# A second product that nobody reads, between the two phases of the inverse's combination

## The edit

Between the two phases of `combine_pe`, in every pair, TensorE gets one more full product that nobody reads. It has the shape and operands of the one at L3045, and writes bank 2, which phase two overwrites. Ahead of it stands a wait for "key squares" of the next pair ("head gate" in the last pair), the wait that already stands ahead of phase two; the old one stays too. Nothing is removed.

```diff
+COMBINE_IDLE = 2
+
+
 def combine_pe(k, p):
 ...
     mm.then_inc(*k.says(PE, "half product", p, 1))
+    pe.wait_ge(*(k.when("key squares", p + 1) if p + 1 < RT else k.when("head gate", p)))
+    pe.matmul(k.ps[:, COMBINE_IDLE, :], k.H[:, 0, 0:P], k.H[:, 0, TC:TA], start=True, stop=True)
     pe.wait_ge(*k.when("spread", p, 1))
     pe.wait_ge(*(k.when("key squares", p + 1) if p + 1 < RT else k.when("head gate", p)))
     for u in range(NU):
         if u % 15 == 0:
             pe.wait_ge(*k.when("half product kept", p, u // 15))
```

## What the kernel has to compute

```python
def step(s, inp):
    r_t, w_t, k_t, v_t, kk_t, b_t = inp
    sa = jnp.einsum('bhij,bhj->bhi', s, kk_t)
    s = s * w_t[:, :, None, :] - sa[..., None] * b_t[:, :, None, :] + v_t[..., None] * k_t[:, :, None, :]
    return s, jnp.einsum('bhij,bhj->bhi', s, r_t)
```

## The kernel as it stood

| | |
|---|---|
| median of 3 runs | 2407.52 us (2406.55 to 2408.95) |
| the profiled execution | 2408.53 us |
| its span, first to last instruction | 2407.2 us |
| outside the span | 1.3 us |
| mean granted TensorE clock | 0.987 of full |
| TensorE busy (matmul) | 2287.7 us, 95% |
| VectorE / ScalarE / GpSimd busy | 72% / 27% / 10% |

### One profiled run, no edit

The page is one execution under the profiler, slowest core; times in us unless marked ns, Lnnn a source line. Parts: engine busy times, 40 slices in busy tenths (PEclk is TensorE's granted clock), DMA queues, the critical chain, the costliest instruction groups (busy, mean ns, idle before and its releaser), DMA issues.

```text
span 2407.2 us, 40169 instructions
## 1 busy us (share of the span) xinstructions
PE 2287.7 (95%) x17226; PEld 1706.8 (71%) x17226; DVE 1734.0 (72%) x2926; ACT 641.1 (27%) x1327; POOL 236.0 (10%) x261
## 2 busy tenths in 40 slices
PE   7999989999997999999999999999998998999998
PEld 3586558888884788888855676766766754768975
DVE  3786477887899888878947869798797226765443
ACT  1324341111002311111033344544544412111111
POOL 2000000201441002024500000000000000000000
PEclk9999999999999999999999999999999899999999
DMA  8132435544542233343213101010010031222102
GB/s 341 71 122 97 144 109 173 173 165 162 177 130 80 88 131 120 133 148 133 106 64 120 39 20 38 5 37 22 21 36 3 20 120 70 70 70 71 36 18 105
DMA packets 43905, 227.95 MB, mean 95 GB/s; under 512 B 4752, under 2 KB 6928, under 8 KB 27600
## 3 DMA queue, kind: packets, MB, share of 16 engines
q1 hardware_dynamic: 23136, 140.56, 16.2%
q0 software_dynamic: 20016, 82.72, 10.0%
q10 hardware_dynamic: 576, 2.11, 0.3%
HBM read 219.07 MB, written 6.29 MB: 94 GB/s over the span
## 4 chain that ended last, share of the span: by engine, by line
PE 84%; DVE 11%; ACT 2%; issue 2%; DMA 1%; POOL 0%; ACTq 0%; DVEq 0%; POOLq 0%
PE ps L689 21%; PE ps L2346 10%; PE ps L911 8%; PE ps L3409 6%; PE ps L3598 3%; PE ps L2124 3%; PE ps L1045 3%; PE ps L461 2%; PE ps L1744 2%; PE ps L2365 2%; PE ps L3793 2%; PE ps L2356 2%; PE ps L3070 1%; PE ps L3035 1%; PE ps L3058 1%
## 5 line engine op out<-in xcount | busy, mean ns | idle before, releaser
L2346 PE MATMUL ps<-H,ring 128*128 128x256 f32 (+1 forms) x832 | 271.4, 487 | 5.4 <-ACT LW L2565 2.6
L689 PE MATMUL ps<-right_sums,left_sums 128*128 128x256 f32 x1056 | 242.8, 379 | 2.7 <-DVE left_sums L669 2.7
L2346 PEld LDWEIGHTS ps<-H,ring 128*128 128x128 f32 x832 | 157.4, 190 | 112.9 <-issue 92.8
L689 PEld LDWEIGHTS ps<-right_sums,left_sums 128*128 128x128 f32 x1056 | 200.5, 190 | 30.6 <-DVE left_sums L669 3.5
L689 PE MATMUL ps<-H,ring 128*128 128x256 f32 x704 | 165.5, 387 | 11.3 <-ACT H L632 11.3
L689 PEld LDWEIGHTS ps<-H,ring 128*128 128x128 f32 x704 | 135.7, 194 | 34.2 <-issue 11.5
L911 PE MATMUL ps<-G,ring 128*128 128x256 f32 x704 | 159.8, 379 | 0.0
L911 PEld LDWEIGHTS ps<-G,ring 128*128 128x128 f32 x704 | 133.8, 190 | 18.2
L381 POOL DMA_DIRECT2D ada_late<-ada_rest x104 | 55.9, 538 | 686.3 <-DVE mod L361 371.3
L756 ACT ACTIVATE C<-U,params_sb 128x512 f32<-128x512 f32 x44 | 35.8, 814 | 316.3 <-DVE U L781 316.3
L689 PE MATMUL ps<-H,left_sums 128*128 128x256 f32 x352 | 87.7, 390 | 0.0
(11 more groups left out here) (639 smaller groups left out, 4941.7 us busy)
## 6 DMA issues: line engine op xcount, KB each, us to landing
ada_late<-ada_rest POOLq DMA_DIRECT2D x104, 512.0 KB, 3.8
ring<-w_up SPq DMA_DIRECT2D x44, 1024.0 KB, 4.8
ring<-w_down SPq DMA_DIRECT2D x16, 1024.0 KB, 4.8
ring<-od_in SPq DMA_DIRECT2D x16, 1024.0 KB, 4.9
ring<-ev_in SPq DMA_DIRECT2D x15, 1024.0 KB, 4.7
ada_early<-ada_rest POOLq DMA_DIRECT2D x24, 512.0 KB, 4.8
ada_first_sb<-ada_first SPq DMA_DIRECT2D x7, 1024.0 KB, 16.5
ring<-ab_in SPq DMA_DIRECT2D x7, 1024.0 KB, 5.8
```

The lines of the kernel that those rows point to most:

```text
L689: return pe.matmul(product(k, n, j), lhsT[:, i, :], rhs[:, i, :], start=(i == 0), stop=(i == 3))
L2346: mm = pe.matmul(k.ps[:, bank + b, 0:tn], wv[:, kk, (i % 2) * P:(i % 2 + 1) * P], k.H[:, kk, t0:t0 + tn], start=(kk == 0), stop=(kk == DT ...
```

## On the chip

New time over old: 1.0022, so close to no change.

The changed kernel took 2415.32 us (median of 13 runs, 2410.57 to 2420.23), the kernel before in runs beside it 2408.95 us (13 runs, 2406.13 to 2416.08). The ratio is 1.0022, with a 95% interval of 1.0013 to 1.0031, so +3.1 to +7.5 us. Each kernel's runs lie up to 10 us apart, far more than the 2.4 us of the first three runs of before.

The account below looks back on a forecast made before the run. The prediction took TensorE, busy for 95% of the span, as the bound, with the new product on its path. 5.3 us (pairs 0 to 4) + 2.2 (pair 5) = 7.5, so 2407.5 + 7.5 = 2415.0 us; 8-in-10 range 2409.1 to 2417.7.

Parts of the forecast that it names:

- nothing is waited for there: Between phase one and phase two: ScalarE's `ZH` copy ends before phase one does, leaving a gap of only 0.04 us.
- 0.54 + 0.52 = 1.06 us: Between the phases at full clock: 0.54 to the product's second pass, 0.52 back to small products, 1.06 us per pair.
- It goes through whole: Pairs 0 to 4: the product's 1.06 us delays everything behind it in full, 5 x 1.06 = 5.3 us.
- missing cover: Between the phases: the old product is covered by ScalarE's copies, the new one is not; rival of a hidden product, 3%.
- a low clock as the likeliest case: Pair 5: the clock falls to half inside phase one, before the product, as in the profile; 58%.
- 12.7 were forecast: Pair 5, phase one to the walk's first load: 12.7 us instead of 10.55, with the clock at half.
- the 2.2 us: Pair 5's term: product at half clock 2.00 us plus 0.19 us ahead of it, together 2.2 us.
- stays low for longer: Rival in pair 5: 3 us more of low clock, 1 us more of excess, +8.5 us in all; 13%.
- 0.35 us for each microsecond of low clock: Pair 5: 4.8 us of excess came with 13.7 us of low clock, so 0.35 us for each.
- The rival's +1.6 us: Clock stays up in pair 5: six products, 6.4 us, less the 4.8 us excess, +1.6 us, 2409.1 us; 24%.

Follow-up runs that it names:

- 2 columns: Changed kernel with the new product's moving columns cut from 512 to 2 in all six pairs: 2412.70 us, ratio 1.0012.
- control: The kernel before, run unchanged for a second trace: 2408.78 us, ratio 0.9996.
- pair 5 alone: The kernel before with the new product between the phases in pair 5 only: 2412.12 us, ratio 1.0008.
- small: Changed kernel with a product of 64 by 64 weights and 32 columns in place of the full one: 2406.32 us, ratio 1.0005.
- both holes in pair 5: Two runs of the kernel before with one full product ahead of phase one in pair 5's idle microsecond: 2406.30 us (1.0000) and 2405.61 us (0.9992).
- no old one: The kernel before without the old unread product ahead of the walk in pair 5: 2408.38 us, ratio 1.0012.
- other hole: The kernel before with five full products, each ahead of the head mean while TensorE waits for VectorE's last mask: 2407.48 us, ratio 0.9996.
- again: The changed kernel run once more for a second trace: 2412.36 us, ratio 1.0021.
- first five: Changed kernel with the new product in pairs 0 to 4 only, none in pair 5: 2413.56 us, ratio 1.0011.
- both: Changed kernel plus a full product in pair 5's idle microsecond ahead of phase one: 2411.61 us, ratio 1.0018.

## Review

### Why the prediction was right

**The number.** The forecast had +7.5 us and a median of 2415.0; measured were +5.3 us and 2415.32. That the medians all but agree is luck in part: before's median in the runs beside the changed kernel was 2408.95, 1.4 us above the 2407.52 that the sum started from. The forecast +7.5 lies at the upper end of the measured interval.

**The place and the price at full clock.** The step "nothing is waited for there" and the sum 0.54 + 0.52 = 1.06 us held: 1.05 us in each pair at full clock of all the kernels that had the product there, and the loads 1.06 us apart. The parts of the price were measured as well: passes alone 0.85 us (the second of two products), which leaves 0.2 us for the full shape among small ones. The Trainium skill ("TensorEngine Tiling (Array Packing)", Key Properties) says that changing the tiling mode drains TensorE. The traces agree with it, though they don't separate it from the larger weight load: a full product of 2 columns costs 0.30 us, a small one none.

**It goes through whole.** The period sums of the traces:

| | us | mean |
|---|---|---|
| no full product between the phases of pairs 0 to 4 (before, control, pair 5 alone, small, both holes in pair 5, no old one, other hole) | 476.50 to 482.29 | 479.05 of 8 |
| with it (changed, again, first five, both) | 482.87 to 486.26 | 484.13 of 4 |

The means are 5.1 us apart, with 5.3 forecast; by the scatter within the two groups that difference has a standard error of 1.0 us. The traces with 2 columns (483.32) and with two products (489.31) have another price and are in neither group. A single trace of each kind would have given anything from 0.6 to 9.8, because of the pauses. The times say the same most clearly where pair 5 stays at full clock in both kernels: +6.0 us for six products between the medians of the two kernels with the hole filled (6.6 between their means, give or take 1.6 by their scatter).

**Hidden by a hole or not.** The forecast's ground for the cost was the missing cover. Shown from the other side: five products ahead of the head mean have no cost that was measured (0.9996), nor has one in pair 5's idle microsecond (1.0000 and 0.9992).

**Pair 5.** The forecast took a low clock as the likeliest case. In the two traces of the changed kernel it came so. To the walk it took 13.24 and 12.2 us, where 12.7 were forecast. The product itself and the gap ahead of it cost the 2.2 us: in the first trace 1891.29 - 1889.29 = 2.00 us from load to load. The term was sized a little short for what comes after: from phase one to ScalarE's last `PB` copy (the second direction's) the changed kernel needs 38.98 and 39.02 us in pair 5, before 36.33, so +2.7 us. The clock was low for 17.1 us in both; in the low traces without one of 512 columns between the phases it was 10.2 (other hole) or 13.7 us (before, 2 columns). That is the rival "stays low for longer", which the forecast priced at 3.2 for pair 5; it was the case in both traces, not a side case of 13%. The forecast's rate behind that price, 0.35 us for each microsecond of low clock, is no general one: the trace with 10.2 us low lost as much as the one with 13.7.

**What the forecast made too little of.** It was that the fall depends on the execution. Of the ten traces of kernels with the old product and without one ahead of phase one, pair 5 is low in five and at full clock in five. The Trainium skill ("TensorE: Matmul & The Clock Gate", Part 1) says that the chip watches TensorE on a schedule of its own, which doesn't start with the kernel. The control agrees: it has its full clock in pair 5, where the same program was low in the earlier trace rows. The low clock of pair 5 can then be in some executions of both kernels. The rival's +1.6 us compares a changed kernel at full clock with a kernel before at half, which is no forecast for a median: before is also at full clock in some executions, and there the product costs +1.05 in pair 5, +6.3 in all. Both cases lie on the slow side, at +6.3 and +7.9 us (5.2 + 2.7), and there is no sign that the product between the phases holds the clock up. In the two low traces of the changed kernel it begins after the fall or at it. Of the four traces with full products there and none ahead of phase one, two are low in pair 5; of the six others, one of them with the 2 columns, three. The measured ratios, 1.0022 and 1.0021, +5.3 and +5.1 us, with intervals up to +7.5, hold +6.3 and not quite +7.9.

**What stays open.** Why a pause called "issue" lasts 0.46 us in one execution and 1.01 in another wasn't tried. That the idle microsecond is what lets the clock fall in pair 5 is likely, not proven. With it filled, all three traces are at full clock in pair 5, which would come by chance once in eight times if half of the executions are low. All 33 executions (in three kernels' runs) have a mean clock of 0.987 or more, while of the 62 executions of before beside them 11 are lower. But the mean holds every fall of the whole kernel: the first trace of before has 0.987 with pair 5 low, and one with the hole filled has 0.987 with pair 5 at full clock. The gain in time is not settled: 0.9992 once and 1.0000 once.

### What to carry to other kernels

An unread product costs what of it lies outside a hole on TensorE. Look at what ends the idle time at the very place: between two phases on TensorE with ScalarE's copy already done there is none, ahead of a wait for another engine there may be a microsecond. In the traces here a product after the fall did not bring the clock back; one in the idle time before the work was never followed by a fall, in three traces. And where runs scatter by 10 us, a stretch of the trace that repeats to 0.01 us measures 1 us six times over in one trace, while the median of a dozen runs can't tell 1 us.

### What the runs showed of the hardware

- A pair of passes (one 32-bit product, 128 by 128 over 512 columns) takes 0.85 to 0.86 us at full clock and 2.0 us with the way back to small products at half clock. Among 64 by 64 products a full one has a fixed cost of about 0.2 us beside its passes (1.05 - 0.85), 0.30 us in all with 2 columns; a small one has none.
- In five of ten traces the granted clock fell to half 1.6 to 2.9 us after an idle time of 1.1 us; in four of them in the middle of densely issued small products (in the kernel before after 2.2 us), in the fifth at the end of phase one. Once low, it stayed low for 10.2 to 17.1 us of small products with one or two full ones among them.
- With nothing to wait for that the profile shows, TensorE pauses by 0.5 to 1.0 us in stretches of many short products, and the pauses differ between executions of one program: by 4.0 us in sum over five pairs.
